# Opening of a decoder trunk: the first modulation rows built in quarters of the features instead of halves

## What was changed

The opening goes by quarters (256 columns) in place of halves (512). A slab load now brings 4 slabs of 256 columns, 512 KB as before. For each quarter TensorE sums the slabs of `on_pe` and VectorE the others, in 256-column steps; TensorE adds the two sums and the bias in PSUM; VectorE scales `x`, multiplies by 1/rms and adds the shift (`first_h_full`); four transposes per quarter take the place of the diagonal products. The first 12 chunks go quarter by quarter, three units each, so each quarter of `h` is followed by three chunks. VectorE now makes the `w_lo` of chunks 0 to 8 ahead of the last quarter of `h`; before, those of chunks 0 to 5 ahead of the second half.

```diff
-FIRST_ORDER = [(u, q) for u in range(EARLY) for q in (0, 1)] + [(u, q) for u in range(EARLY) for q in (2, 3)]
+QUARTER = D // 4
+FIRST_ORDER = [(u, q) for q in range(4) for u in range(EARLY)]
...
-FIRST_STEPS = [(1, 0, k) for k in range(2, 8)] + [(0, 1, k) for k in range(8)] + [(1, 1, k) for k in range(ADA_FIRST)]
-FIRST_SHIFT, FIRST_SCALE, LATE_SHIFT = 6, 14, 22
+def on_pe(n, q):
+    return (0, 4) if q else ((0, 1, 4, 5), (0, 1, 2, 4, 5))[n]
+FIRST_STEPS = [(n, q, k) for q in range(4) for n in (0, 1) for k in range(8) if k not in on_pe(n, q)]
...
             first_slabs(0, 0, 0)
             for order, n in enumerate(PARTS):
                 bias(0, n, order)
-            for pair in range(1, 4):
-                first_slabs(0, 0, pair)
+            first_slabs(0, 0, 1)
+            first_row(0)
+            first_slabs(1, 0, 0)
+            first_slabs(1, 0, 1)
             sp.dma_start(KC[:, 0:P], consts_d[:, 0:P]).then_inc(ident_landed, 16)
-            first_row(0)
-            for pair in range(4):
-                first_slabs(1, 0, pair)
-            for g in range(3):
-                chunk(g)
...
+            def first_row_slabs(n, q):
+                for i, k in enumerate(on_pe(n, q)):
+                    pe.wait_ge(ada_first[4 * q + 2 * n + k // 4], 16)
+                    mm(PS[:, 6 + n, 0:QUARTER], CS[:, k:k + 1].to_broadcast([P, P]),
+                       PSLAB[:, 8 * n + k, q * QUARTER:(q + 1) * QUARTER], start=(i == 0), stop=False)
+            def first_row_rest(n, q):
+                pe.wait_ge(first_used, first_steps_of(n, q)[1])
+                mm(PS[:, 6 + n, 0:QUARTER], ones, part(PARTS[n])[:, q * QUARTER:(q + 1) * QUARTER], start=False, stop=True)\
+                    .then_inc(a_ps.sem if n == 0 and q == 3 else first_rows, 1)
...
-                    if s == 0 and c == 3:
-                        late_scale_row()
-                    if s == 0 and c in (4, 5):
-                        for tt in range(TT):
-                            (first_turn if c == 4 else first_shifts)(1, tt)
+                    if s == 0 and c in (2, 5, 8):
+                        first_row_slabs(0, c // 3 + 1)
+                        first_row_rest(0, c // 3 + 1)
+                        first_row_slabs(1, c // 3 + 1)
+                    if s == 0 and c in (3, 6, 9):
+                        first_row_rest(1, c // 3)
+                        first_turn(c // 3)
...
+            def first_h_full(q):
+                cs = slice(q * QUARTER, (q + 1) * QUARTER)
+                dve.wait_ge(first_rows, 2 * q + 2 if q < 3 else 7)
+                for tt in range(TT):
+                    dve.scalar_tensor_tensor(Y[:, tt, cs], Y[:, tt, cs], RB[:, tt:tt + 1], PS[:, 7, 0:QUARTER], ALU.mult,
+                                             ALU.add).then_inc(late_h if q else f_ok.sem, 1)
...
             x_root(0, 0)
+            first_steps(0, 0)
             x_root(0, 1)
-            first_steps(0, 2)
-            first_scale_row(0)
-            for tt in range(TT):
-                first_x_scale(0, tt)
-                first_diagonal(tt)
-            first_steps(2, FIRST_SHIFT)
-            split_to(0)
-            first_h_lo(0)
-            split_to(1)
-            first_steps(FIRST_SHIFT, 10)
-            split_to(2)
-            first_steps(10, FIRST_SCALE)
-            split_to(3)
-            first_scale_row(1)
-            first_x_scale(1, 0)
-            first_x_scale(1, 1)
-            first_steps(FIRST_SCALE, 18)
-            split_to(4)
-            first_steps(18, LATE_SHIFT)
-            dve.wait_ge(first_used, LATE_SHIFT)
-            dve.sem_inc(ada_used.sem, ADA_FIRST)
-            split_to(5)
-            first_h_lo(1)
+            first_x_scale(0)
+            first_steps(1, 0)
+            first_h_full(0)
+            for q in range(4):
+                split_to(3 * q)
+                first_h_lo(q)
+                if q == 3:
+                    break
+                split_to(3 * q + 1)
+                first_steps(0, q + 1)
+                split_to(3 * q + 2)
+                first_steps(1, q + 1)
+                if q == 2:
+                    dve.wait_ge(first_used, len(FIRST_STEPS))
+                    dve.sem_inc(ada_used.sem, ADA_FIRST)
+                first_x_scale(q + 1)
+                first_h_full(q + 1)
```

More of the change, by code:

```diff
@@ L243, in __call__, with first_steps_of @@
         self.need(self.mark(ins))
-FIRST_STEPS = [(1, 0, k) for k in range(2, 8)] + [(0, 1, k) for k in range(8)] + [(1, 1, k) for k in range(ADA_FIRST)]
-FIRST_SHIFT, FIRST_SCALE, LATE_SHIFT = 6, 14, 22
+def on_pe(n, q):
+    return (0, 4) if q else ((0, 1, 4, 5), (0, 1, 2, 4, 5))[n]
+FIRST_STEPS = [(n, q, k) for q in range(4) for n in (0, 1) for k in range(8) if k not in on_pe(n, q)]
+def first_steps_of(n, q):
+    m = [i for i, step in enumerate(FIRST_STEPS) if step[0:2] == (n, q)]
+    return m[0], m[-1] + 1
 def vector_table(b_forget, pool_scale, conv_w, conv_b, dt_bias, a_log, d_skip, ssm_norm):
@@ L319, in build @@
         DUMMY = SMALL[:, 17:18]
-        DG, dg_off = sb("rstd_diagonal", [P, TT, P])
+        _, dg_off = sb("rows_area", [P, TT, P])
         ZF = at("dt_by_feature", [P, T], F32, dg_off)
@@ L422, in build @@
         first_used = sem("ada_first_used")
-        first_a_ps = sem("first_half_scale_row_in_psum")
+        first_rows = sem("first_rows_in_psum")
         first_pre = [sem(f"first_pre_row_landed{s}") for s in range(2)]
-        late_x = sem("second_half_x_scaled")
+        late_h = sem("late_h_by_token")
         ada_used = Signal(sem("ada_used"), 24)
@@ L608, in pre_row @@
                 if t == 1:
-                    sp.wait_ge(late_x, 2)
+                    sp.wait_ge(late_h, 6)
                 else:
@@ L620, in _, with first_slabs @@
                             (KC[:, K_DEC:K_N], consts_d[:, K_DEC:K_N], dec_landed)]
[L622 to L628, removed]
+            def first_slabs(n, q, i):
+                col = PARTS[n] * D + q * QUARTER
+                sp.dma_start(PSLAB[:, 8 * n + 4 * i:8 * n + 4 * i + 4, q * QUARTER:(q + 1) * QUARTER],
+                             w_ada[0, 4 * i * P:(4 * i + 4) * P, col:col + QUARTER].rearrange("(k p) n -> p k n", p=P))\
+                    .then_inc(ada_first[4 * q + 2 * n + i], 16)
             def first_row(half):
@@ L639, in _ @@
                 bias(0, n, order)
-            for pair in range(1, 4):
-                first_slabs(0, 0, pair)
+            first_slabs(0, 0, 1)
+            first_row(0)
+            first_slabs(1, 0, 0)
+            first_slabs(1, 0, 1)
             sp.dma_start(KC[:, 0:P], consts_d[:, 0:P]).then_inc(ident_landed, 16)
-            first_row(0)
-            for pair in range(4):
-                first_slabs(1, 0, pair)
-            for g in range(3):
-                chunk(g)
[L648 to L659, removed]
+            for q in range(4):
+                if q:
+                    first_slabs(0, q, 0)
+                    first_slabs(0, q, 1)
+                    chunk(2 * q)
+                    if q == 2:
+                        first_row(1)
+                    first_slabs(1, q, 0)
+                    first_slabs(1, q, 1)
+                    chunk(2 * q + 1)
+                else:
+                    chunk(0)
+                    chunk(1)
+            for g in range(8, N_RAW):
                 chunk(g)
@@ L734, in ffn_in @@
                 ready = None
-                if s == 0 and c == 0:
-                    pe.wait_ge(hh_ok.sem, hh_ok.at(0, 2))
+                if s == 0 and u == 0:
+                    pe.wait_ge(hh_ok.sem, hh_ok.at(0, q + 1))
                     def ready():
-                        pe.wait_ge(hl_ok.sem, hl_ok.at(0, 2))
-                if s == 0 and c == 2 * EARLY:
-                    pe.wait_ge(hl_ok.sem, hl_ok.at(0, 4))
+                        pe.wait_ge(hl_ok.sem, hl_ok.at(0, q + 1))
                 token_chunk(g, q, unit_banks(s, u), HH, HL, KD, (0, 1), ready).then_inc(w_used, 1)
@@ new lines, in first_row_rest, with first_turn @@
+            def first_row_rest(n, q):
+                pe.wait_ge(first_used, first_steps_of(n, q)[1])
+                mm(PS[:, 6 + n, 0:QUARTER], ones, part(PARTS[n])[:, q * QUARTER:(q + 1) * QUARTER], start=False, stop=True)\
+                    .then_inc(a_ps.sem if n == 0 and q == 3 else first_rows, 1)
+            def first_turn(q):
+                for tt in range(TT):
+                    if q == 0:
+                        pe.wait_ge(f_ok.sem, scaled(0, tt + 1))
+                    else:
+                        pe.wait_ge(late_h, 2 * (q - 1) + tt + 1)
+                    for k in range(2):
+                        ins = pe.transpose(PS[:, 6, k * T + tt * P:k * T + (tt + 1) * P],
+                                           Y[:, tt, (2 * q + k) * P:(2 * q + k + 1) * P], ident)
@@ L1190, in _ @@
             pe.wait_ge(c_ok, 1)
-            first_scale_row()
-            first_pair_of_shifts()
-            for tt in range(TT):
```

(63 more changed lines are left out.)

## What the kernel has to compute

```python
mod = jax.nn.silu(c) @ w_ada[i] + b_ada[i]
sh1, sc1, g1, sh2, sc2, g2, sh3, sc3, g3 = jnp.split(mod, 3 * N_SUBLAYERS, axis=-1)
h = modulate(rms_norm(x, norm_pre[i, 0]), sh1, sc1)     # h * (1 + scale) + shift
y = swiglu_ffn(h, w_ffn_in[i, 0], w_ffn_out[i, 0])
x = x + 0.5 * g1[:, None, :] * rms_norm(y, norm_post[i, 0])
```

## Where the time went without the edit

| | us |
|---|---|
| median of 3 runs | 1525.65 (1524.27 to 1527.26) |
| the profiled execution, its own time | 1524.69 |
| its span in the trace | 1522.9 |
| TensorE busy | 1493.4 (98%) |
| VectorE busy | 1132.7 (74%) |
| ScalarE busy | 780.8 (51%) |

### One profiled run, no edit

The page is one execution under the profiler, slowest core; times in us unless marked ns, Lnnn a source line. Parts: engine busy times, 40 slices in busy tenths (PEclk is TensorE's granted clock), DMA queues, the critical chain, the costliest instruction groups (busy, mean ns, idle before and its releaser), DMA issues.

```text
span 1522.9 us, 20261 instructions
## 1 busy us (share of the span) xinstructions
PE 1493.4 (98%) x7904; PEld 1270.8 (83%) x7904; DVE 1132.7 (74%) x1337; ACT 780.8 (51%) x972; POOL 165.6 (11%) x96
## 2 busy tenths in 40 slices
PE   7999999999999999999999999999999999999998
PEld 4788888998988887888878888799889888878886
DVE  5887867867897988677686776766878979775453
ACT  3444455556474456444464444654746545554443
POOL 0000002303411210000000000040324011000000
PEclk9999999999999999999999999999999999999999
DMA  9898967656677856888768887665567777566652
GB/s 353 283 301 295 319 210 211 174 151 188 204 242 244 264 193 202 263 272 274 246 203 262 281 265 252 175 189 162 165 200 232 240 248 248 165 186 187 185 190 96
DMA packets 199780, 343.44 MB, mean 226 GB/s; under 512 B 18547, under 2 KB 109939, under 8 KB 199685
## 3 DMA queue, kind: packets, MB, share of 16 engines
q1 hardware_dynamic: 181540, 276.08, 57.3%
q10 hardware_dynamic: 18144, 66.07, 13.2%
HBM read 341.05 MB, written 1.05 MB: 225 GB/s over the span
## 4 chain that ended last, share of the span: by engine, by line
PE 86%; DVE 9%; issue 2%; ACT 2%; DMA 1%; SPq 0%; POOL 0%; ACTq 0%; DVEq 0%; POOLq 0%
PE ps L717 16%; PE ps L710 16%; PE ps L718 16%; PE ps L796 6%; PE ps L794 6%; PE ps L795 6%; PE ps L1156 4%; PE ps L1158 4%; PE ps L1157 4%; DVE w_lo L1529 2%; DVE ada_acc L1545 1%; PE ps L752 1%; DVE ada_acc L1557 1%; DMA ada_slab_first<-in_w_ada 1%; PE ps L1027 1%
## 5 line engine op out<-in xcount | busy, mean ns | idle before, releaser
L1529 DVE TENSOR_TENSOR w_lo<-w_raw,w_hi 128x1024 fp32r<-128x1024 f32 x480 | 611.6, 1296 | 122.4 <-ACT w_hi L1218 121.9
L1218 ACT ACTIVATE w_hi<-w_raw 128x1024 fp32r<-128x1024 f32 x490 | 507.2, 1053 | 350.4 <-DMA w_raw<-in_w_ffn_in 128.0
L717 PE MATMUL ps<-w_hi,h_hi 128*128 128x512 f32 x994 | 394.0, 396 | 4.4 <-DVE w_lo L1529 3.1
L718 PE MATMUL ps<-w_lo,h_hi 128*128 128x512 f32 x994 | 388.1, 390 | 0.0
L710 PE MATMUL ps<-w_hi,h_lo 128*128 128x512 f32 x994 | 385.7, 391 | 0.0
L717 PEld LDWEIGHTS ps<-w_hi,h_hi 128*128 128x128 f32 x994 | 187.0, 188 | 44.8 <-DVE w_lo L1529 4.6
L710 PEld LDWEIGHTS ps<-w_hi,h_lo 128*128 128x128 f32 x994 | 186.6, 188 | 40.9 <-DVE h_lo L1685 1.2
L718 PEld LDWEIGHTS ps<-w_lo,h_hi 128*128 128x128 f32 x994 | 187.2, 188 | 37.0
L1156 PE MATMUL ps<-h_hi,w_hi 128*128 128x256 f32 x704 | 201.6, 286 | 0.0
L1158 PE MATMUL ps<-h_hi,w_lo 128*128 128x256 f32 x704 | 199.1, 283 | 0.0
L1157 PE MATMUL ps<-h_lo,w_hi 128*128 128x256 f32 x704 | 199.1, 283 | 0.0
(11 more groups left out here) (285 smaller groups left out, 1674.6 us busy)
## 6 DMA issues: line engine op xcount, KB each, us to landing
w_raw<-in_w_ffn_in SPq DMA_DIRECT2D x352, 256.0 KB, 3.7
w_raw<-in_w_in SPq DMA_DIRECT2D x168, 512.0 KB, 3.7
ada_slab<-in_w_ada ACTq DMA_DIRECT2D x126, 512.0 KB, 4.7
w_raw<-in_w_ffn_out SPq DMA_DIRECT2D x88, 512.0 KB, 4.3
ada_slab_first<-in_w_ada SPq DMA_DIRECT2D x16, 512.0 KB, 8.8
w_raw<-in_w_ssm_out SPq DMA_DIRECT2D x16, 512.0 KB, 4.7
w_raw<-in_w_out SPq DMA_DIRECT2D x16, 512.0 KB, 3.5
w_raw<-in_w_pool_out SPq DMA_DIRECT2D x8, 512.0 KB, 3.7
```

The source lines that it names most:

```text
L717: mm(out, hi[:, k, tok(tt)], wh[:, cs], start=(k == 0), stop=False)
L718: mm(out, hi[:, k, tok(tt)], wl[:, cs], start=False, stop=False)
L1218: fn(WH[:, n % N_HI, 0:width], RAW[:, n % N_RAW, 0:width], ACT.Copy).then_inc(w_hi, 1)
L1529: dve.tensor_tensor(WL[:, n % N_RAW, 0:width], RAW[:, n % N_RAW, 0:width], WH[:, n % N_HI, 0:width], ALU.subtract).then_inc(w_lo, 1)
```

## Timing with the edit

Change in run time: +0.45%.

| | us |
|---|---|
| before, median of 6 runs | 1525.36 (1524.27 to 1527.26) |
| changed kernel, median of 6 runs | 1532.46 (1530.37 to 1535.08) |
| ratio to before | 1.0045, 95% interval 1.0034 to 1.0057 |
| the profiled execution, its own time; its span | 1532.33; 1530.4 |

A forecast was written before the change was run, and what follows sets the result against it. TensorE bounds from about 50 us, so chunk 13's start decides: first product 7.5 us earlier, VectorE gives most back, unit 0's turn waits about 3 us, chunk 13 starts 1 us later; 1526.5 us, 8 in 10 between 1520.5 and 1532.

The forecast's parts named there:

- The start: Opening, TensorE's first product: claimed near 20 us, 7.5 us earlier than the 27.55 us of before.
- The smaller first request: Opening's first quarter: asks for 3.3 MB in place of 4.3 MB, so its shift slabs land near 15 us.
- VectorE's pace: Opening's quarters on VectorE: 0.62 us per 256-column step, 13.7 us a quarter, chunk 9 near 61 us.
- The step that failed: After h_lo: four w_lo and two slab steps delay unit 0's turn about 3 us; chunk 13 near 76.5 us, 1 us later.
- a slower end at 1531 us: Last quarter on TensorE: pauses and a late w_lo add some 5 us, ending at 1531 us; any slower end had chance 0.31.
- the pauses of each quarter: TensorE idle for part of each of three quarters; with a late w_lo, some 5 us in all in the slower case.

## Looking back

### Why the prediction was wrong

The opening builds the normalised input `h` of the first sub-layer, and the first weights come in chunks. Before TensorE can use a chunk, ScalarE rounds it (`w_hi`) and VectorE takes the rest (`w_lo`). With quarters, chunk 9 is the first that needs the last quarter of `h`. VectorE also adds up later slabs of `w_ada`, in the slab steps. Once a unit's last quarter is multiplied, its gating (silu of the gate columns, times the up columns) gives an activation that TensorE turns. Chunk 13 is the first one behind the turns of units 0 to 2; the forecast took its start for the measure of the whole change.

**The main cause.** The kernel was slower by 7.1 us because SyncE asked for weights too late. Three loads for the next sub-layer, its scale row and two bias rows, stand in SyncE's queue between chunks 11 and 12, and each waits for a step of the opening. With quarters the end of the opening came later: its last turn ended at 60.0 us in place of 52.1. The row waited 14.2 us for the last quarter of `h`, and the second bias load for a clearing by GpSimd that follows the last turn and ended at 61.0. The DMA engines moved 34 and 0 GB/s between 50 and 55 and between 55 and 60 us. Chunks 12 to 14 were asked for from 61.34 us, where the kernel before asked from 53.42. ScalarE began to round the last of them at 69.74 us and only then, in its program's order, made the silu of unit 0; TensorE stood 7.03 us for the turn that needs it. With the three loads asked for nine chunks later, the wait was 3.03 us and the kernel took 1527.8 us in place of 1532.5; the same move in the kernel before changed nothing (1526.0 us against 1525.4). The three were moved together. No run tells their shares apart, but the clearing that ended at 61.0 us says that the second bias load alone would have held the weights almost as long. The other 2.3 us were the two slab steps that stood ahead of the first gating: with the slab steps moved two chunks later as well the kernel took 1525.46 us.

**The start, right.** The forecast had the first product near 20 us, 7.5 us earlier; it came at 18.78 us, 8.8 us earlier than the 27.55 of before. The smaller first request was sized well: the steps over the shift slabs began at 14.76 us, where the forecast had the slabs land near 15.

**VectorE's pace, right.** The forecast had 0.62 us for a 256-column step, where half a 512-column step would be 0.44, and chunk 9 near 61 us. Six steps took 3.42 us, of which the last is 0.48 busy: (3.42 - 0.48) / 5 = 0.59 us each; chunk 9 started at 60.80 us. So halving the columns of a chained step took a third off its time, from 0.88 to 0.59 us, and the three quarters after the first product took 42 us between them (18.78 to 60.80), 14.0 us each where the forecast had 13.7. Chunk 9 itself had started at 63.35 us in the kernel before, so 2.5 us were still won there.

**The step that failed.** The forecast had unit 0's turn wait about 3 us and chunk 13 start near 76.5 us. That was counted from VectorE's work alone, four `w_lo` and two slab steps; the landing of the weights was put at nothing, without a reason. The wait was 7.03 us and chunk 13 started at 82.27. The 3 us were the right size for the work that was counted: with the three loads moved the wait was 3.03 us. What the forecast left out is that a later end of the opening holds the queue that asks for weights. The bias loads wait for the last turn in both kernels; the row's wait was moved by one line:

```diff
             def pre_row(t):
                 if t == 1:
-                    sp.wait_ge(late_x, 2)
+                    sp.wait_ge(late_h, 6)
```

In the kernel before the row was asked for at 44.5 us, without a wait, and weight requests went on at 53.4 us, behind the bias loads; in the changed one at 59.6 and 61.3. A second thing made it count: unit 0 is now complete at chunk 9 in place of 7, and ScalarE's program rounds chunks up to 14 ahead of its silu, where it rounded up to 12. No run separates this from the late requests. The Trainium skill, "DMA: Bandwidth & Descriptors", section "Anatomy of one DMA — SWDGE (gpsimd) path", notes that DMA engines do not wait on semaphores and that any such wait happens on the issuing sequencer before dispatch. The trace agrees, for loads issued by SyncE: it asked for nothing between 45.4 and 59.55 us.

**The cost on top of the wait.** The forecast charged the wait alone. The products of chunk 11 that follow the 7.03 us of idle ran at 0.43 us from one to the next, until about 77.5 us, when they went back to 0.23: chunk 11 took 4.40 us (74.32 to 78.72) in place of the 2.84 of before, some 1.6 us more. The mean granted clock of 70 to 75 us was 0.59, against 1.00 before. With the three loads moved, after 3.03 us of idle, the same happened (chunk 11 took 4.38 us); with the slab steps two chunks later as well, after 1.65 us, it did not (2.83 us). From chunk 9 to chunk 13 the changed kernel needs 82.27 - 60.80 = 21.5 us where the kernel before needed 75.20 - 63.35 = 11.9: the 9.6 us between them are 7.0 of idle, 1.6 of slow products, and the rest mostly the one turn more that falls in that stretch and the slower turn after the idle. Less the lead of 2.5 us they are the 7.1 us of the result. The Trainium skill, "TensorE: Matmul & The Clock Gate", section "What's actually happening", says that the throttled state is the default and that activity releases it; the trace agrees on the release: products came every 0.43 us from 74.3 us on and every 0.23 us from about 77.5 us on, with TensorE at work all the while.

**What the forecast's judgement of the change was worth.** With the three loads moved alone, so that the weights came in time as the forecast assumed, chunk 13 started at 77.48 us and the kernel took 1527.78 us, ratio to before 1.0020 (1.0010 to 1.0029); the forecast had 76.5 and 1526.5. The difference of about 1 us is less than the 1.5 us of slow products, which the forecast did not charge. With the slab steps two chunks later as well the opening by quarters took 1525.46 us, ratio 0.9999 (0.9990 to 1.0008): it wins nothing. Most of the early start is spent on VectorE's shorter, dearer steps: of the 8.5 us at the first product, 3.8 were left at chunk 9 in that trace (59.51 against 63.35), 1.4 at chunk 13 after a wait of 1.65 us, and 0.5 at the first product of the FFN's output.

**Chance.** The forecast named a slower end at 1531 us, near the measured 1532.5, but by another path: the pauses of each quarter and a late `w_lo` were to add up on TensorE. They did not, since chunk 9 came 2.5 us earlier than in the kernel before. That the two numbers lie close is luck.

### What to carry to other kernels

When a change moves a signal later, list every engine and queue that waits for it, those that have no part in the work above all: a load that is not urgent, in the same queue as the weights and ahead of them, holds the weights back as long as its own wait lasts. Such a load belongs behind as many weight requests as its use allows. And where ScalarE or VectorE rounds weights ahead in the same program that makes the next activation, a late chunk that nobody needs yet stops the activation that TensorE does need.

### What the runs showed of the hardware that was not expected

A wait of TensorE can cost more than its length. After 7.03 and 3.03 us of idle some 3 us of products ran at a granted clock of 0.50, which is 1.2 GHz in place of 2.4, and chunk 11 took some 1.5 us longer in both cases; after 7.28 us, with the slab steps moved alone, all of chunk 11 ran so, in 5.27 us in place of 2.84. After 1.65 us none did. Shortening the wait from 3.03 to 1.65 us thus made chunk 11 shorter by 4.38 - 2.83 = 1.55 us as well. The length of the last gap alone does not settle it. In the kernel before products slowed to 0.43 us each from 46.7 to 50.1 us, one microsecond after a gap of 2.23 us had ended, and in the changed kernel from 33.4 to 36.8 us, after gaps of only 0.89 and 0.79 us. The stretches of 45 to 50 us before and of 32 to 36 us in the changed kernel, mean granted clock third from the end:

```profile
45.00:50.00 5.00, 4.30 (x12) 3.47 (x13) 4.45 (x6) 0.00 (x0) 0.00 (x0) 0.67 1.07 386
```
```profile
32.00:36.00 4.00, 3.64 (x11) 2.90 (x12) 3.50 (x6) 2.22 (x3) 0.00 (x0) 0.66 1.09 385
```

What makes the clock fall after one gap and not after another stays open here.

Moving eight slab steps off the gating's path made the changed kernel slower, not faster, when they were pressed together to one a chunk (1535.3 us against 1532.5). With the three loads moved too, VectorE stood 6.9 us for slabs, which have two buffers, and TensorE behind it (1530.4 us). Spaced as before and two chunks later, again with the loads moved, the same steps won 2.3 us (1525.5 us against 1527.8).
